# The sets of 32x32 products of layer one, each moved between two projection steps

## The diff under test

The sets of small products keep their order among themselves, and so do the projection steps; on TensorE the two lists are put together in another way. Before, sq2, sq2p, sq3 and sq3p stand in one row, and r0 to r4 come behind them, with sq4 after r1. After, one step stands between each two sets from sq2 to merge0. VectorE's table gets a tap between sq2 and sq2p and between k_lerp and sq3p; ada0 goes from behind sq4 to behind turn1, ada1 behind merge1. ScalarE takes wk0 and wk1 (the rounding of weights) later, GpSimd takes `below` ahead of wk0. No instruction is added or dropped. FIRST_ORDER gets the same edit for the first pass.

```diff
 ORDER = {
     "tensor": """
         tA mm0 bonus_sum' tV k0 w_up gate0' k1 k2 k3 gate1' gate2' gate3' f_sum2 k4 k5 gate4' mm1 N gate5' gate6' k6
-        gate7' k7 Z sq1 tK tB sq2 sq2p sq3 sq3p r0 r1 sq4 r2 r3 r4 off0 r5 r6 merge0 kk_sum r7 off1 v0 v1
-        v2 v3 merge1 v4 v5 v6 v7 PAt U0 PA G C glu0 glu1 chain1 glu2 chain2 glu3 chain3 glu4 glu5 glu6 glu7 chain4
+        gate7' k7 Z sq1 tK tB r0 sq2 r1 sq2p r2 sq3 r3 sq3p r4 sq4 r5 off0 r6 merge0 kk_sum r7 v0 off1 v1
+        v2 merge1 v3 v4 v5 v6 v7 PAt U0 PA G C glu0 glu1 chain1 glu2 chain2 glu3 chain3 glu4 glu5 glu6 glu7 chain4
         val0 val1 chain5 val2 val3 val4 val5 val6 chain6 val7 U Y y""",
     "vector": """
         mm0 val_done' tV tap0 tap25' cum tap26' tap27' powers tap28' tap29' f_norm mm1 N tap30' N_t carry tap1 tap2
-        sq1 tap3 tB tap4 sq2 sq2p k_lerp sq3p f_out tap5 sq4 ada0 tap6 turn0 tap7 tap8 merge0 tap9 ada1 turn1 tap10
-        tap11 tap12 tap13 tap14 tap15 merge1 tap16 PAt tap17 G tap18 C tap19 chain1 chain2 ada2 chain3 kk_norm tap20
+        sq1 tap3 tB tap4 sq2 tap5 sq2p k_lerp tap6 sq3p f_out tap7 sq4 turn0 tap8 tap9 merge0 turn1 ada0 tap10 tap11
+        tap12 merge1 tap13 ada1 tap14 tap15 tap16 PAt tap17 G tap18 C tap19 chain1 chain2 ada2 chain3 kk_norm tap20
         ada3 chain4 A chain5 B r_lerp chain6 R U rk v_lerp tap21 tap22 tap23 tap24 V""",
     "scalar": """
-        tA wval0' wval1' decay f_square f_log f_root powers wgate0' wgate1' before rate gate_done' N sq1 Z wk0 k_copy wk1 sq2
-        tK sq3 off0 kk_sq off1 kk_root r_copy wr0 wr1 wv0 v_copy U0 PA wv1 wglu0 V glu_done t1 wglu1""",
+        tA wval0' wval1' decay f_square f_log f_root powers wgate0' wgate1' before rate gate_done' N sq1 Z k_copy sq2 wk0
+        tK sq3 wk1 off0 kk_sq off1 kk_root r_copy wr0 wr1 wv0 v_copy U0 PA wv1 wglu0 V glu_done t1 wglu1""",
     "gpsimd": """
-        prior wgate0' inner wgate1' k_diff wk0 below wk1 r_diff wr0 wr1 wv0 wv1 v_diff wglu0 wglu1 wval0
+        prior wgate0' inner wgate1' k_diff below wk0 wk1 r_diff wr0 wr1 wv0 wv1 v_diff wglu0 wglu1 wval0
         wval1"""}
 LAST_ORDER = {
...
-        gate7' gate0 gate1 gate2 gate3 gate4 gate5 gate6 gate7 cg00 sq2 sq2p sq3 sq3p mean2 mean3 mean4 mean5 mean6
+        gate7' gate0 gate1 gate2 gate3 sq2 gate4 sq2p gate5 sq3 gate6 sq3p gate7 cg00 mean2 mean3 mean4 mean5 mean6
-        tA f_square f_log f_root wval0' wval1' N sq1 wgate0' Z tK wgate1' gate_done' gate_done sq2 sq3 off0 wgate0 wgate1
+        tA f_square f_log f_root wval0' wval1' N sq1 wgate0' Z tK wgate1' gate_done' sq2 sq3 gate_done off0 wgate0 wgate1
```

More of the change, by code:

```diff
@@ L1103 @@
         glu5 glu6 glu7 val0 val1 val2 val3 val4 val5 val6 val7 tA^ mm0^ bonus_sum tV^ k0^ w_up^ k1^ k2^ k3^ k4^ k5^
-        mm1^ N^ k6^ k7^ Z^ sq1^ tK^ tB^ sq2^ sq2p^ sq3^ sq3p^ r0^ r1^ sq4^ r2^ r3^ r4^ off0^ r5^ r6^ merge0^
-        kk_sum^ r7^ off1^ v0^ v1^ v2^ v3^ merge1^ v4^ v5^ v6^ v7^ PAt^ U0^ PA^ G^ C^ glu0^ glu1^ chain1^ glu2^
+        mm1^ N^ k6^ k7^ Z^ sq1^ tK^ tB^ r0^ sq2^ r1^ sq2p^ r2^ sq3^ r3^ sq3p^ r4^ sq4^ r5^ off0^ r6^ merge0^
+        kk_sum^ r7^ v0^ off1^ v1^ v2^ merge1^ v3^ v4^ v5^ v6^ v7^ PAt^ U0^ PA^ G^ C^ glu0^ glu1^ chain1^ glu2^
         chain2^ glu3^ chain3^ glu4^ glu5^ glu6^ glu7^ chain4^ val0^ val1^ chain5^ val2^ val3^ val4^ val5^ val6^
@@ L1109 @@
         cum powers carry k_lerp kk_norm A B r_lerp R rk v_lerp V mm0^ val_done tV^ tap0^ cum^ powers^ mm1^ N^ N_t^
-        carry^ tap1^ tap2^ sq1^ tap3^ tB^ tap4^ sq2^ sq2p^ k_lerp^ sq3p^ tap5^ sq4^ ada0^ tap6^ turn0^ tap7^ tap8^
-        merge0^ tap9^ ada1^ turn1^ tap10^ tap11^ tap12^ tap13^ tap14^ tap15^ merge1^ tap16^ PAt^ tap17^ G^ tap18^ C^
+        carry^ tap1^ tap2^ sq1^ tap3^ tB^ tap4^ sq2^ tap5^ sq2p^ k_lerp^ tap6^ sq3p^ tap7^ sq4^ turn0^ tap8^ tap9^
+        merge0^ turn1^ ada0^ tap10^ tap11^ tap12^ merge1^ tap13^ ada1^ tap14^ tap15^ tap16^ PAt^ tap17^ G^ tap18^ C^
         tap19^ chain1^ chain2^ ada2^ chain3^ kk_norm^ tap20^ ada3^ chain4^ A^ chain5^ B^ r_lerp^ chain6^ R^ U^ rk^
@@ L1115 @@
         decay wk0 powers before rate k_copy kk_sq wk1 wr0 kk_root r_copy v_copy wr1 wv0 wv1 wglu0 V glu_done wglu1 tA^
-        wval0 wval1 decay^ powers^ before^ rate^ N^ sq1^ Z^ wk0^ k_copy^ wk1^ sq2^ tK^ sq3^ off0^ kk_sq^ off1^ kk_root^
+        wval0 wval1 decay^ powers^ before^ rate^ N^ sq1^ Z^ k_copy^ sq2^ wk0^ tK^ sq3^ wk1^ off0^ kk_sq^ off1^ kk_root^
         r_copy^ wr0^ wr1^ wv0^ v_copy^ U0^ PA^ wv1^ wglu0^ V^ glu_done^ t1^ wglu1^""",
     "gpsimd": """
-        prior wk0 k_diff wk1 wr0 wr1 wv0 wv1 wglu0 r_diff v_diff wglu1 wval0 wval1 prior^ inner^ k_diff^ wk0^
-        below^ wk1^ r_diff^ wr0^ wr1^ wv0^ wv1^ v_diff^ wglu0^ wglu1^ wval0^ wval1^"""}
+        prior wk0 k_diff wk1 wr0 wr1 wv0 wv1 wglu0 r_diff v_diff wglu1 wval0 wval1 prior^ inner^ k_diff^ below^
+        wk0^ wk1^ r_diff^ wr0^ wr1^ wv0^ wv1^ v_diff^ wglu0^ wglu1^ wval0^ wval1^"""}
 ORDER = {
```

## The computation

```python
z = h @ even_w_in[j]
a_val, a_glu, a_gate, r, k, v, wd, ad, b_gate = split_cols(z, EVEN_SIZES)
ya = conformer_conv(a_val, a_glu, conv_w[j], conv_vec[j]) * jax.nn.silu(a_gate)   # 31 taps per channel
yb = rwkv7_mix(r, k, v, wd, ad, ...)                                              # 16 heads of 64
...
def rwkv7_step(state, inp):
    r_t, w_t, k_t, v_t, kk_t, a_t = inp
    sa = jnp.einsum('bhvk,bhk->bhv', state, -kk_t)
    state = (state * w_t[:, :, None, :] + sa[..., None] * (kk_t * a_t)[:, :, None, :]
             + v_t[..., None] * k_t[:, :, None, :])
    y = jnp.einsum('bhvk,bhk->bhv', state, r_t)
    return state, y
```

## The kernel as it stood

| | before |
|---|---|
| time, median of 3 (us) | 1766.77 (1765.31 to 1768.53) |
| the profiled execution (us) | 1764.11, its span 1762.4 |
| PE busy (us) | 1664.6 (94%) |
| VectorE busy (us) | 1235.5 (70%) |
| ScalarE, GpSimd busy (us) | 806.0 (46%), 795.9 (45%) |
| 31-tap sums of VectorE, L1599 (us) | 214.2, x240 |
| PE waits for W of L1647 (transposes), 90 to 800 us | 9.2 in 8 waits, longest 1.7 |

### Profiler output for the unedited kernel

The page is one execution under the profiler, slowest core; times in us unless marked ns, Lnnn a source line. Parts: engine busy times, 40 slices in busy tenths (PEclk is TensorE's granted clock), DMA queues, the critical chain, the costliest instruction groups (busy, mean ns, idle before and its releaser), DMA issues.

```text
span 1762.4 us, 38758 instructions
## 1 busy us (share of the span) xinstructions
PE 1664.6 (94%) x16172; PEld 1267.4 (72%) x16172; DVE 1235.5 (70%) x2231; ACT 806.0 (46%) x1505; POOL 795.9 (45%) x713
## 2 busy tenths in 40 slices
PE   5899999999989899999999999999999999999997
PEld 5677776777776668757777777787777778777766
DVE  7578878988879788269997777535887436355553
ACT  3544444454443273365544444434767433444443
POOL 3534334344342245457883222544545545544433
PEclk9999999999999999999999999999999999999998
DMA  7212311312313123212221111123222232433312
GB/s 305 95 63 74 110 54 70 121 51 74 121 51 133 38 96 125 96 48 73 84 96 49 37 37 37 61 96 108 72 84 71 82 99 81 140 115 117 109 57 90
DMA packets 51902, 155.12 MB, mean 88 GB/s; under 512 B 5888, under 2 KB 12032, under 8 KB 51600
## 3 DMA queue, kind: packets, MB, share of 16 engines
q1 hardware_dynamic: 51728, 152.65, 25.6%
HBM read 150.50 MB, written 2.13 MB: 87 GB/s over the span
## 4 chain that ended last, share of the span: by engine, by line
PE 66%; DVE 20%; ACT 5%; issue 4%; POOL 2%; DVEq 0%; POOLq 0%; ACTq 0%
PE bank L524 16%; PE bank L528 14%; PE bank L525 14%; PE bank L1272 7%; PE bank L2360 3%; DVE ya L1599 2%; DVE best L2468 2%; DVE lru_xc L2852 2%; DVE score L2471 2%; PE bank L3077 1%; PE bank L1230 1%; PE bank L2390 1%; PE bank L3092 1%; DVE probs_t L2515 1%; PE bank L570 1%
## 5 line engine op out<-in xcount | busy, mean ns | idle before, releaser
L498 POOL TENSOR_TENSOR w_lo<-raw,w_hi 128x512 fp32r<-128x512 f32 (+2 forms) x434 | 578.6, 1349 | 603.2 <-ACT w_hi L480 591.7
L524 PE MATMUL bank<-h_hi,w_hi 128*128 128x512 f32 x1368 | 578.1, 423 | 10.2 <-ACT h_hi L973 2.5
L528 PE MATMUL bank<-h_lo,w_hi 128*128 128x512 f32 x1368 | 543.3, 397 | 10.8 <-DVE h_lo L941 6.3
L525 PE MATMUL bank<-h_hi,w_lo 128*128 128x512 f32 x1368 | 541.5, 396 | 0.0
L480 ACT ACTIVATE w_hi<-raw 128x512 fp32r<-128x512 f32 (+2 forms) x434 | 248.1, 603 | 252.7 <-PE bank L528 172.0
L524 PEld LDWEIGHTS bank<-h_hi,w_hi 128*128 128x128 f32 x1368 | 260.9, 191 | 100.2 <-issue 34.0
L528 PEld LDWEIGHTS bank<-h_lo,w_hi 128*128 128x128 f32 x1368 | 260.7, 191 | 77.1 <-DVE h_lo L941 11.4
L525 PEld LDWEIGHTS bank<-h_hi,w_lo 128*128 128x128 f32 x1368 | 261.5, 191 | 57.4 <-issue 9.3
L1599 DVE SCALAR_TENSOR_TENSOR ya<-padded,vecs,ya 128x512 f32<-128x512 f32 x240 | 214.2, 893 | 3.9
L3153 DVE CUSTOM_DVE_ANT_0 fox_probs<-bank,fox_keybias 128x128 f32<-128x128 f32 (+3 forms) x64 | 28.9, 488 | 84.7 <-PE bank L3077 84.4
L524 PE MATMUL bank<-own_hi,w_hi 128*128 128x512 f32 x208 | 82.9, 398 | 1.6 <-ACT own_hi L973 1.6
(11 more groups left out here) (412 smaller groups left out, 2826.8 us busy)
## 6 DMA issues: line engine op xcount, KB each, us to landing
raw<-even_in SPq DMA_DIRECT2D x57, 512.0 KB, 3.7
raw<-odd_in SPq DMA_DIRECT2D x39, 512.0 KB, 3.2
raw<-ada SPq DMA_DIRECT2D x32, 512.0 KB, 4.0
raw<-fox_in SPq DMA_DIRECT2D x25, 512.0 KB, 3.3
raw<-lru_in SPq DMA_DIRECT2D x24, 512.0 KB, 3.2
ada_first<-ada SPq DMA_DIRECT2D x16, 512.0 KB, 13.7
raw<-even_out SPq DMA_DIRECT2D x16, 512.0 KB, 3.3
raw<-odd_out SPq DMA_DIRECT2D x16, 512.0 KB, 3.3
```

The source lines that it names most:

```text
L498: e.tensor_tensor(k.w_lo[s % NSPLIT][:, at], k.raw[n % NRAW][:, at], k.w_hi[s % NSPLIT][:, at].bitcast(F32), ALU.subtract).then_inc(*did(" ...
L524: e.matmul(out, hi[:, w], x[i][0], start=start and i == 0, stop=False, skip_group_check=True)
L525: e.matmul(out, lo[:, w], x[i][0], start=False, stop=False, skip_group_check=True)
L528: m = e.matmul(out, hi[:, w], x[i][1], start=False, stop=stop and i == kt - 1, skip_group_check=True)
```

## Measured

New time over old: 1.0063, so slower.

The changed kernel takes 1776.93 us, the median of five runs (1775.02 to 1781.74), beside 1766.77 for the kernel before: a ratio of 1.0063, 95% interval 1.0049 to 1.0076. It is slower by 10 us where 14 us less was forecast. The traces of the changed kernel are of the execution of 1779.33 us.

The account below looks back on a forecast made before the run. TensorE was taken to bound this stage; 3.2 us gained less 0.3 and 1.1 gave 1.8 us a pass, 14 us over eight. It predicted 1753 us, 8 in 10 between 1744 and 1763.

Parts of the forecast that it names:

- VectorE has idle time in front of its own additions and should follow: On VectorE, ahead of its additions for the sets: idle time there lets it keep up with TensorE; no cost was put on it.
- the losses among the sets would go: On TensorE among the sets: steps fill sq3's 1.72 us wait and end 1.5 us of half clock, 3.2 us a pass.
- a set standing alone costs 0.08 us more: On TensorE: a set between steps takes 0.89 us, not 0.81; 0.3 us a pass for four sets.
- off0 would wait 1.1 us for VectorE: On TensorE at off0: it comes too early for VectorE's addition of sq4 and waits about 1.1 us in each pass.
- a little less: In the first and last passes: the gain is a little under the 1.8 us a pass forecast.
- The way to the other side that was named: At off0: its wait restores low clock (1.5 us), taps delay sets 0.8; 0.5 us a pass worse, 1771 us; slower 0.08.
- The sum for the sets, 1.8 us a pass: On TensorE, net per pass: 3.2 us of losses gone, less 0.3 for sets alone, less 1.1 for off0's wait.

## Looking back

### Why the prediction was wrong

The main cause of the slower time is a load that the change made late. VectorE's table puts the two products ada0 and ada1 later in each pass; they read their operand in place in the ring of four raw weight buffers, and the weights of the glu projection go into the buffer that ada1 frees. These land late, and ScalarE waits 1.7 to 2.0 us for them. Behind them in its order stands its copy of U0, a product that it brings out of PSUM. TensorE needs that copy for C, the products that follow the sets, and so it waits 2.4 to 2.7 us at C in each of seven passes. Moving the two products early again, with nothing else, took the changed kernel from 1776.9 to 1758.0 us. Fetching glu into a buffer that no ada product holds, with all tables as changed, gave 1754.5 us (the kernel before took 1764.7 on that chip). Moving the two products late in the kernel before gave 1800.0.

- **"VectorE has idle time in front of its own additions and should follow" is the step that failed.** VectorE did follow; C never waited for it. But the forecast priced the moved entries only as VectorE's time and asked which results the sets need from them. The ada products give the sets nothing. What they give is a free buffer, and no term of the sum stood for it. It cost 18 us of TensorE's waiting and the half clock behind it.
- **That C had room** was not asked. In the kernel before, U0's copy ended at 390.21 and C began at 390.26. The change also took one projection step out of the stretch between off1 and U0. With this there was no slack for ScalarE's wait of 1.85 us: 2.51 us of wait at C came out in that pass. Putting off1 back ahead of that step alone gave 1778.6 us, since ScalarE then stands longer for the same load.
- **That the losses among the sets would go** (a wait of 1.72 us in front of sq3, and about 1.5 us of half clock behind the sets, 3.2 us a pass) was right in kind. Over seven passes the wait is gone, the granted clock from sq1 to PAt, the end of the sets, is 1.00 in place of 0.87 to 0.93, and this stretch takes 169.3 us in place of 183.8. The sizes were read from one pass and were off both ways: the wait was 1.0 us a pass on the mean, and the clock missing from full came to about 2.7 us a pass (an estimate: 0.07 to 0.13 of stretches of 25 to 28 us).
- **That a set standing alone costs 0.08 us more** was too little. The 0.89 us for such a set came out. But the 0.81 us that it was set against, a quarter of four sets in a row, held a pause of 0.29 us and some half clock; at full clock sq2p begins 0.56 us behind sq2. That is about 0.33 us more a set, and about 1 us a pass by these rows where 0.3 was reckoned (an estimate).
- **That off0 would wait 1.1 us for VectorE** was right in its place and over-sized: 0.2 to 0.5 us in five of seven passes, 2.1 us in all. In the pass that the forecast was read from the additions of sq3p and sq4 start 2.56 us apart, not 2.89. There the first operation on the output of the pass before took 0.90 us after the change and 1.17 before it; 1.17 was a long case, the others among the sets took 0.71 to 1.02. A pause of 0.18 us in sq4 also gave VectorE time.
- **The low clock came back elsewhere.** In six of seven passes the clock is half around C (0.57 over 4 us in one of them), and C to the first state takes 19.3 us over seven passes in place of 11.9. In the kernels in which the wait at C is gone or at most 0.4 us it is 13.3 or less. So the late load costs twice: up to C the passes take 18.4 us more, nearly all of it waiting, and behind C 7.4 us more. The Trainium skill ("TensorE: Matmul & The Clock Gate", part 1) says that this clock has two levels, half and full, and that activity decides. The traces agree on the levels: every grant on record is 1.0 or 0.5.
- **The last pass** was to gain "a little less" than the others. It lost 3 us (48.5 to 51.5 from sq1 to first state): sq3 waits 3.5 us for its transpose, not 1.7. With that pass's table put back beside the early ada products the stretch took 48.3 us; the kernel's time did not move by more than the runs scatter.
- **The way to the other side that was named**, the low clock coming back behind a wait at off0, with 1771 us, foresaw that a new wait would bring the clock down, and put it at the wrong wait.

The sum for the sets, 1.8 us a pass, is near what they gave (14.5 us over seven passes, 2.1 each), but partly by luck: the clock and the set standing alone were priced too low, the wait for the transposes and that of off0 too high, and a fall of 5 us in TensorE's pauses was in no term. With the load kept off its path the whole change gains 10 us, not 14; without that it loses 10.

### What to carry to other kernels

An instruction that reads a ring buffer in place is also the release of that buffer. Before it is moved in an engine's order, follow the buffer: which load waits for it, who consumes that load, what stands behind that consumer in its own order, and how much slack the bottleneck engine has there (here 0.05 us, from the end of U0's copy to the start of C). If an entry must move late, change the order in which the ring is filled, so that what is wanted next does not sit behind it. And price a loss that recurs from all its passes: the wait of 1.72 us in the pass that was read was 1.0 us on the mean of seven.

### What the runs showed of the hardware

Runs of small products stop in the middle of a set with no engine to wait for: 14.2 us in 12 pauses before the change, up to 2.3 us each, and 9.2 us in 17 after it, the longest 1.8 us inside merge0. With the sets in a row the kernels have 14.2 and 15.7 us of them, with the sets spread out 7.0 to 12.2; they were in no sum.

The Trainium skill ("Runtime: NRT & Kernel Launch", instruction fetch mechanics) says that an engine's instructions are refilled in blocks of 16 KiB and that crossing one is mostly hidden. The profile of the kernel before shows 128 packets and 2.10 MB on the instruction queue, 16.4 KB each. Each of the 12 pauses before and each of the 17 after ended 2.2 to 2.9 us after such a packet had begun, and the time that lies so far behind a packet is only about a sixth of the time among the sets (worked out from the packet times in the traces). So the pauses go with the fetch of a block, and it is not hidden there if it causes them; that it does was not tried.
